# Idle matmuls in two waits, a chunk split in halves, and reordered level and gate steps in a decoder layer

### What does this kernel compute?

```python
def mixer(x, w_in, fox_fb, gla_a_up, gla_a_b, gla_norm_g, w_branch, w_out):
    (fq, fk, fv, ff, gq, gk, gv, ga, gr, mq, mk, mv, gates) = jnp.split(x @ w_in, SPLIT_POINTS, axis=-1)
    y_fox = forgetting_attention(heads(fq, FOX_HEADS), heads(fk, FOX_HEADS), heads(fv, FOX_HEADS), ff + fox_fb)
    log_a = jax.nn.log_sigmoid((ga @ gla_a_up + gla_a_b).astype(F32)) / GLA_TAU
    o_gla = gated_linear_attention(heads(gq, GLA_HEADS), heads(gk, GLA_HEADS), heads(gv, GLA_HEADS),
                                   heads(log_a, GLA_HEADS))
    y_gla = head_rms_norm(o_gla, gla_norm_g) * jax.nn.silu(gr)
    y_moba = block_sparse_attention(heads(mq, MOBA_HEADS), heads(mk, MOBA_HEADS), heads(mv, MOBA_HEADS))
    ys = jnp.stack([y_fox, y_gla, y_moba], axis=2)
    up = jnp.einsum('bsnc,ncd->bsnd', ys, w_branch)
    g = jax.nn.sigmoid(gates.reshape(B, S, N_BRANCH, D_MODEL))
    return jnp.sum(g * up, axis=2) @ w_out

x = layer_norm(ALPHA * x + mixer(...)) ; x = layer_norm(ALPHA * x + moe(x))
# moe: top 4 of 32 experts per token, clamped SwiGLU, weighted sum
```

### What does the change do?

TensorE issues 16 matmuls on a zeroed tile before the first projection tile and 11 on constants after `route_ready`, all into bank 0, with no reader. Chunk 1 is loaded and split in two halves, and the tile `GQ` waits for the first half alone. In `EARLY`, level 0 moves behind tile FK + 1 and every later level by one step. In the attention, `carry(3)` moves behind the score of step 1 and the gate columns of that step; the gate columns of step 2 come right after it, and every later stretch of gate columns one step earlier.

```diff
-EARLY = [("mt", SMALL), ("mt", GQ), ("mt", GK), ("decay", 0), ("mt", FQ), ("mt", FQ + 1), ("mt", FK), ("level", 0),
-         ("mt", FK + 1), ("level", 1), ("tok", 0), ("tok", 1), ("level", 2), ("tok", 2), ("tok", 3), ("level", 3),
-         ("tok", 4), ("tok", 5), ("level", 4), ("tok", 6), ("tok", 7), ("level", 5), ("mt", MQ), ("level", 6),
-         ("mt", MQ + 1), ("level", 7), ("mt", MK), ("mt", MK + 1), ("carry", 0), ("tok", 8), ("carry", 1), ("tok", 9),
+EARLY = [("mt", SMALL), ("mt", GQ), ("mt", GK), ("decay", 0), ("mt", FQ), ("mt", FQ + 1), ("mt", FK), ("mt", FK + 1),
+         ("level", 0), ("tok", 0), ("tok", 1), ("level", 1), ("tok", 2), ("tok", 3), ("level", 2), ("tok", 4), ("tok", 5),
+         ("level", 3), ("tok", 6), ("tok", 7), ("level", 4), ("mt", MQ), ("level", 5), ("mt", MQ + 1), ("level", 6),
+         ("mt", MK), ("level", 7), ("mt", MK + 1), ("carry", 0), ("tok", 8), ("carry", 1), ("tok", 9),
          ("tok", 10), ("carry", 2)] + [("tok", n) for n in range(11, 16)]
 POOL_MIX = ()
 UNITS = 2 * HEADS * TT
...
         assert small_at[0] <= nc.sbuf_usable_end, (small_at[0], nc.sbuf_usable_end)
 
         w_r = at("w_r", [P, KT, E], F32, D0 + 16384)
+        zeros = at("zeros", [P, 4 * P], BF16, D0 + 12288)
         onehot_s = at("onehot_s", [P, TT * TOPK, P], F32R, C0)
         unused = at("unused", [P, E], F32, C0 + 19456)
         logits = at("logits", [P, TT, E], F32, C0 + 20992)
...
                 s = c % RAW_MIX
                 if c >= RAW_MIX:
                     sp.wait_ge(m_lo, c - RAW_MIX + 1)
-                sp.dma_start(raw[s][:, :], wmix[c]).then_inc(mix_in[s], 16)
+                if c == 1:
+                    sp.dma_start(raw[1][:, 0:D], wmix[1][:, 0:D]).then_inc(half_in, 16)
+                    sp.dma_start(raw[1][:, D:CW], wmix[1][:, D:CW]).then_inc(mix_in[1], 16)
+                else:
+                    sp.dma_start(raw[s][:, :], wmix[c]).then_inc(mix_in[s], 16)
                 if c == 1:
                     for to, src in ((cst[:, :], cf[:, 0:3 * P + 17]), (cst_b_in[:, :], cb)):
                         sp.dma_start(to, src).then_inc(cst_in, 16)
...
                 c, j = chunk_of(mt)
                 if ks[0] == 0:
-                    weights(c)
+                    if mt == GQ:
+                        pe.wait_ge(early_lo, 6)
+                    else:
+                        weights(c)
                     if mt >= 4:
                         pe.wait_ge(proj_read, mt - 3)
                 for k in ks:
                     if mt == SMALL:
-                        pe.wait_ge(x_lo, k // 2 + 1)
+                        pe.wait_ge(early_lo, k // 2 + 2)
                     o = (j * KT + k) * P
                     last = split3(bank[mt % 4][:, :], w_hi[c % 2][:, o:o + P], w_lo[c % 2][:, o:o + P],
                                   xT_hi[:, k, :], xT_lo[:, k, :], k == 0, k == KT - 1)
...
                             last = transpose(bank[6 + i][:, t * P:(t + 1) * P], y_gla[:, t, i * P:(i + 1) * P])
                 last.then_inc(carry_pe, 1)
 
+            def keep_running(n, lhs, rhs):
+
+                for _ in range(n):
+                    pe.matmul(bank[0][:, :], lhs, rhs, start=True, stop=True)
+
+            pe.wait_ge(early_lo, 1)
+            keep_running(16, zeros[:, 0:P], zeros[:, :])
             for kind, n in EARLY:
                 if kind == "mt":
                     columns(n)
...
             pe.wait_ge(pool_ready, 2)
             pe.wait_ge(y_scaled, 1)
             for s in range(FILL_STEPS):
-                if s == 1:
-                    carry(3)
                 if s < UNITS:
                     branch, h, qt = unit(s)
                     if s >= 2:
...
                     pe.matmul(bank[4 + s % 2][:, qt * P:n], ident_b, causal, start=False, stop=True,
                               skip_group_check=True).then_inc(score_done, 1)
                 if s == 1:
-                    columns(*fill(s))
+                    columns(*fill(1))
+                    carry(3)
+                    columns(*fill(2))
                     pe.wait_ge(yT_lo_ready, 2)
                 if 1 <= s <= UNITS:
                     u = s - 1
...
                     for kt in range(unit(u)[2] + 1):
                         last = transpose(bank[6][:, kt * P:(kt + 1) * P], probs[u % 2][:, kt * P:(kt + 1) * P])
                     last.then_inc(pT_done, 1)
-                if s != 1:
-                    columns(*fill(s))
+                if s != 1 and s + (s > 0) < FILL_STEPS:
+                    columns(*fill(s + (s > 0)))
                 if 2 <= s < UNITS + 2:
                     u = s - 2
                     branch, h, qt = unit(u)
...
             pe.wait_ge(route_ready, 1)
+            keep_running(11, ident_b, cst_b[:, 0:4 * P])
             pe.wait_ge(first.gathered, 16)
             for h in range(2):
                 transposes4(first, bank[7 - h], x_rows, 512 * h)
...
             def high(c):
 
+                if c == 1:
+                    act_e.wait_ge(half_in, 16)
+                    A(w_hi[1][:, 0:D], raw[1][:, 0:D], ACT.Copy).then_inc(early_hi, 1)
+                    act_e.wait_ge(mix_in[1], 16)
+                    A(w_hi[1][:, D:CW], raw[1][:, D:CW], ACT.Copy).then_inc(m_hi, 1)
+                    return
                 act_e.wait_ge(mix_in[c % RAW_MIX], 16 * (c // RAW_MIX + 1))
                 if c >= 2:
                     act_e.wait_ge(used, mix_free(c))
...
             high(0)
             for h in range(4):
                 act_e.wait_ge(x_in[h], 16)
-                A(xT_hi[:, 2 * h:2 * h + 2, :], xT_in[:, 2 * h:2 * h + 2, :], ACT.Copy).then_inc(x_hi, 1)
+                A(xT_hi[:, 2 * h:2 * h + 2, :], xT_in[:, 2 * h:2 * h + 2, :], ACT.Copy).then_inc(early_hi, 1)
             high(1)
             for kind, n in EARLY:
                 if kind == "mt":
...
             def low(c):
 
+                if c == 1:
+                    dve.wait_ge(early_hi, 5)
+                    TTO(w_lo[1][:, 0:D], raw[1][:, 0:D], w_hi[1][:, 0:D].bitcast(F32), ALU.subtract).then_inc(early_lo, 1)
+                    dve.wait_ge(m_hi, 2)
+                    TTO(w_lo[1][:, D:CW], raw[1][:, D:CW], w_hi[1][:, D:CW].bitcast(F32), ALU.subtract).then_inc(m_lo, 1)
+                    return
                 dve.wait_ge(m_hi, c + 1)
                 if c - 1 in POOL_MIX:
                     dve.wait_ge(m_lo, c)
...
                 TTO(q_dec[n % 2][:, :], g_q[:, :], ratio[:, :], ALU.mult)
                 TTO(k_dec[n % 2][:, :], g_k[:, :], ratio[:, :], ALU.mult).then_inc(qk_ready, 1)
 
+            dve.memset(zeros[:, :], 0.0).then_inc(early_lo, 1)
             low(0)
             for h in range(4):
-                dve.wait_ge(x_hi, h + 1)
+                dve.wait_ge(early_hi, h + 1)
                 TTO(xT_lo[:, 2 * h:2 * h + 2, :], xT_in[:, 2 * h:2 * h + 2, :], xT_hi[:, 2 * h:2 * h + 2, :].bitcast(F32),
-                    ALU.subtract).then_inc(x_lo, 1)
+                    ALU.subtract).then_inc(early_lo, 1)
             low(1)
             for kind, n in EARLY:
                 if kind == "decay":
```

More of the change, by code:

```diff
@@ L291, in build_kernel @@
         ln2_in, acc_in, out_done = sem("ln2_in"), [sem(f"acc_in{t}") for t in range(TT)], sem("out_done")
-        m_hi, m_lo, x_hi, x_lo = sem("m_hi"), sem("m_lo"), sem("x_hi"), sem("x_lo")
+        m_hi, m_lo, early_hi, early_lo = sem("m_hi"), sem("m_lo"), sem("early_hi"), sem("early_lo")
         used, first_tile, token_tile, proj_read = sem("used"), sem("first_tile"), sem("token_tile"), sem("proj_read")
@@ L315, in build_kernel @@
         extra_in, extra_step, extra_ready = sem("extra_in"), sem("extra_step"), sem("extra_ready")
-        end_step, gather_begun, extra_hot, extra_table = (
-            sem(n) for n in ("end_step", "gather_begun", "extra_hot", "extra_table"))
+        end_step, half_in, gather_begun, extra_hot, extra_table = (
+            sem(n) for n in ("end_step", "half_in", "gather_begun", "extra_hot", "extra_table"))
         experts_done, end_var, end_std, end_ready, token_step, token_ready, end_sum = (
```

### What does the profiler show before the change?

One profiled execution on the slowest core, in us unless ns is written; L12 is line 12 of the kernel. 1 busy time (PEld: TensorE's weight loads), 2 busy tenths in 40 slices (PEclk: granted clock), 3 DMA queues, 4 the chain that ended last, 5 costly groups with the idle time before them and its releaser, 6 DMA issues.

```text
span 1627.4 us, 22373 instructions
## 1 busy us (share of the span) xinstructions
PE 1565.8 (96%) x7488; PEld 1252.0 (77%) x7488; DVE 1332.8 (82%) x1150; ACT 1027.7 (63%) x895; POOL 400.0 (25%) x310
## 2 busy tenths in 40 slices
PE   7899999999969999999999999999999999999996
PEld 5677666887858888888888888888888788888883
DVE  4653333546569999999999999999999999999996
ACT  4433434332247777777777777777777777777771
POOL 3000000000004422224432223442222443222330
PEclk9999999999979999999999999999999999999999
DMA  8122011225369999999999999999999999999953
GB/s 304 56 76 78 27 52 52 104 102 201 164 257 386 393 405 392 391 391 368 387 366 387 384 387 380 372 372 380 384 383 383 375 377 375 385 382 385 379 178 130
DMA packets 76400, 477.04 MB, mean 293 GB/s; under 512 B 12744, under 2 KB 14232, under 8 KB 23320
## 3 DMA queue, kind: packets, MB, share of 16 engines
q1 hardware_dynamic: 66136, 451.81, 70.7%
q0 software_dynamic: 10224, 24.68, 6.4%
HBM read 463.78 MB, written 23.67 MB: 300 GB/s over the span
## 4 chain that ended last, share of the span: by engine, by line
PE 89%; DVE 6%; ACT 3%; issue 1%; DMA 1%; SPq 0%; ACTq 0%; POOL 0%; POOLq 0%; DVEq 0%
PE bank L821 15%; PE bank L823 14%; PE bank L825 14%; PE bank L835 7%; PE bank L838 7%; PE bank L836 7%; PE bank L570 5%; PE bank L572 5%; PE bank L571 5%; PE bank L575 4%; PE bank L712 1%; PE bank L688 1%; ACT w_hi L985 1%; PE bank L810 1%; DVE scoreT L1311 1%
## 5 line engine op out<-in xcount | busy, mean ns | idle before, releaser
L1425 DVE TENSOR_TENSOR w_lo<-raw,w_hi 128x2048 fp32r<-128x2048 f32 x384 | 865.7, 2286 | 42.4 <-ACT w_hi L1123 41.1
L1123 ACT ACTIVATE w_hi<-raw 128x2048 fp32r<-128x2048 f32 x384 | 731.6, 1914 | 109.8 <-PE bank L825 103.7
L821 PE MATMUL bank<-w_hi,xe_hi 128*128 128x512 f32 x1024 | 412.5, 403 | 1.8 <-DVE w_lo L1425 1.8
L823 PE MATMUL bank<-w_lo,xe_hi 128*128 128x512 f32 x1024 | 400.3, 391 | 0.0
L825 PE MATMUL bank<-w_hi,xe_lo 128*128 128x512 f32 x1024 | 316.5, 390 | 0.0
L821 PEld LDWEIGHTS bank<-w_hi,xe_hi 128*128 128x128 f32 x1024 | 192.8, 188 | 52.4 <-issue 16.1
L1693 POOL COPY six_now<-row_ix 128x1 int32 (+1 forms) x31 | 64.3, 2075 | 661.1 <-ACT y_sb L1161 661.1
L825 PEld LDWEIGHTS bank<-w_hi,xe_lo 128*128 128x128 f32 x1024 | 192.5, 188 | 41.9
L823 PEld LDWEIGHTS bank<-w_lo,xe_hi 128*128 128x128 f32 x1024 | 193.1, 189 | 36.2
L835 PE MATMUL bank<-w_hi,aT_hi 128*128 128x512 f32 x512 | 199.3, 389 | 1.5 <-DVE aT_lo L1491 1.5
L836 PE MATMUL bank<-w_lo,aT_hi 128*128 128x512 f32 x512 | 199.2, 389 | 0.0
(11 more groups left out here) (225 smaller groups left out, 1825.1 us busy)
## 6 DMA issues: line engine op xcount, KB each, us to landing
raw<-in_wexp SPq DMA_DIRECT2D x384, 1024.0 KB, 8.0
raw<-in_wmix SPq DMA_DIRECT2D x29, 1024.0 KB, 4.8
bias_row<-bias_scratch SPq DMA_DIRECT2D x192, 3.0 KB
xT_in<-in_xT SPq DMA_DIRECT2D x4, 512.0 KB, 7.2
x<-in_x SPq DMA_DIRECT2D x1, 2048.0 KB, 7.7
x_scratch<-x SPq DMA_DIRECT2D x4, 512.0 KB, 5.8
end_x<-acc_scratch SPq DMA_DIRECT2D x4, 512.0 KB, 5.0
out<-ln_t SPq DMA_DIRECT2D x4, 512.0 KB, 2.6
```

The lines of the kernel that those rows point to most:

```text
L821: pe.matmul(banks[b][:, :], xe_hi[:, k, :], w_hi[s][:, cols[b]], start=half == 1 and k == 0, stop=False)
L823: pe.matmul(banks[b][:, :], xe_hi[:, k, :], w_lo[s][:, cols[b]], start=False, stop=False)
L1123: A(w_hi[j % 4][:, :], raw[j][:, :], ACT.Copy).then_inc(first.hi, 1)
L1425: TTO(w_lo[j % 4][:, :], raw[j][:, :], w_hi[j % 4][:, :].bitcast(F32), ALU.subtract)\
```

### How long did it take before?

| | before |
|---|---|
| median of 3 runs (lowest to highest) | 1630.62 us (1627.91 to 1630.88) |
| the profiled execution: its time, its span | 1629.21 us, 1627.4 us |
| mean granted TensorE clock | 0.986 of full speed |
| TensorE matmul busy | 1565.8 us (96%) |
| VectorE, ScalarE, GpSimd busy | 1332.8, 1027.7, 400.0 us |
| moved by DMA | 477.04 MB, mean 293 GB/s |
| TensorE's share of the chain that ended last | 89% |

### Faster or slower?

Run time stayed within half a per cent, down by 0.23%.

| | before | after |
|---|---|---|
| median (lowest to highest) | 1629.18 us (1627.38 to 1631.73), 12 runs | 1626.05 us (1623.50 to 1628.14), 12 runs |
| ratio after to before, 95% interval | | 0.9977 [0.9969, 0.9986] |
| the profiled execution: time, span | 1629.21, 1627.4 us | 1626.44, 1624.6 us |
| mean granted TensorE clock | 0.986 | 0.988 |
| TensorE matmul busy | 1565.8 us | 1572.0 us |

The account below looks back on a forecast made before the run. TensorE was taken to bound the kernel. Start 2.8, levels 4, y_gla 3.5 and gather 2 summed to 12.3 us saved, giving 1619 us, range 1613 to 1625.

Parts of the forecast that it names:

- what is gained early should reach the end: Whole kernel: from about 500 us on nothing is altered, so what is gained earlier should reach the end.
- somewhat less if a clock drops again: Whole kernel: the summed gain of 12.3 us would be somewhat smaller if a clock drops again.
- The start, 2.8 us: First projection tiles: idle matmuls raise the clock before x, chunk 1's half is split just in time; second tile 2.8 us earlier.
- The levels, 4 us: Level matmuls that waited 7.6 us for VectorE's masked copies: one step later gives the copies more cover, net 4 us.
- The new wait for chunk 4: Before the first token tile: TensorE waits about 3 us, as VectorE must split chunk 5 ahead of level 0.
- y_gla, 3.5 us: Attention: a gate stretch of about 2 us fills the 3.6 us wait; faster transposes and matmuls follow; net 3.5 us.
- The gather, 2 us: After the 6.5 us wait, eight transposes and first matmuls run at fast clock: 2 us, if eleven matmuls raise it.

### Why was the prediction wrong?

The direction was right and the size was not: 12.3 us were forecast, to 1619 us in a range of 1613 to 1625, and 3.1 us were measured (1629.18 to 1626.05, ratio 0.9977 [0.9969, 0.9986]).

**The main cause.** The step that failed is the claim that what is gained early should reach the end. It was argued from the stages after 500 us, which are unaltered; the attention between, from 160 to 300 us, is not. TensorE fills the time between attention steps with gate matmuls, 24 to a tile, in stretches of 9, 9 and 6. Moving the transposes of `y_gla` brought every stretch forward by one step, and so the stretch of 6 instead of one of 9 came to stand ahead of the transposes that wait for VectorE after a weight split. Three waits grew by 0.7 us each (1.13 to 1.80, 0.75 to 1.42, 1.50 to 2.19), and the granted clock fell to 1.2 GHz behind the first of them and behind another wait, of 1.3 us (0.6 before), for the low half of `yT`. The lead over the kernel before went from 7.6 us at unit 5 of the attention to 2.2 at the last unit, and from 7.2 to 3.2 and 7.5 to 3.5 in the traces of two other kernels with the new pattern. With nothing but the cut of the gate tiles altered, so that the short stretch fell in its old step, the waits were 1.13, 0.73 and 1.49 us again, no fall came, the lead stayed at 7.3 us to the last unit, and the kernel took 0.9954 [0.9940, 0.9967] of the time before: about 3.7 us less than the changed one, worked out as (0.9977 - 0.9954) x 1629, or 2.7 us by the two medians, which come from different sessions. With the whole attention part undone it took 0.9964 [0.9950, 0.9978]: the part cost as much as it brought, or more.

The profiled execution ended 2.8 us ahead, 9.5 short of the forecast. Of these, 5.4 were lost in the attention; 1.9 were never gained in the start and the levels, 0.8 at `y_gla` and 1.1 at the gather, and 0.3 went between the attention and the gather. The forecast did allow for "somewhat less if a clock drops again"; the two drops in the attention, with the longer waits ahead of them, took 4.5 us.

**The start, 2.8 us.** The idle matmuls were to bring TensorE to its fast clock before x arrives. In the profiled execution the second tile began 2.6 us earlier and the step after two more tiles 2.7, but by luck: in the traces of four variants of the changed kernel that share this start it was 1.0 to 1.2 us at that later step. TensorE stands still for 2.2 to 3.6 us between the last idle matmul and x, and in these four about eight of the first 13 real matmuls took 0.63 us, at 1.2 GHz. Little of the difference was left where the attention began: the lead there was 4.9 us in the profiled execution and 3.4 to 4.7 in the four.

**The levels, 4 us.** Mis-sized. Start and levels were to give 6.8 us together and gave these 3.4 to 4.9. The new wait for chunk 4 was foreseen and is 2.97 us long; that the clock would fall behind it was not, and 14 matmuls ran at 0.43 instead of 0.23 us, 6 to 13 in three other traces. Two of these traces enter this tile within 0.1 us of each other: with 13 slow matmuls the lead where the attention began was 3.4 us, with 6 it was 4.6. With 13 idle matmuls in the wait the tile ran at full clock and the lead was 4.7 us, only 0.1 more than with 6 slow ones, since the next level then waited 1.04 us for VectorE's copy. So VectorE's chain of copies, products and weight splits, which now splits two chunks ahead of the first copy, limits the levels when the slow spell is short, and TensorE's clock when it is long, as in the changed kernel's profiled execution, where the next level started 1.9 us after the copy it needs. In the time of the kernel the bridged wait does not show (0.9971 [0.9960, 0.9982]).

**y_gla, 3.5 us.** Near: the wait went from 3.6 to 1.0 us, and the lead grew by 2.7 us from the first unit to unit 5, with the short stretch in its old step too. Part of it is the clock: with the old order of the attention the lead grew by 1.5 us as well, as the transposes behind the same wait of 3.6 us took 1.09 us there and 1.97 in the kernel before. By these traces the new order alone is worth 1.2 to 2.7 us.

**The gather, 2 us.** Failed, though the eleven idle matmuls did raise the clock and the eight transposes took 1.09 instead of 1.94 us. The clock fell again after the gaps of 0.8 and 0.98 us around them, and the lead grew by 0.9 us only. In three other traces, one of them with 18 idle matmuls instead of 11, the clock held, the first expert's matmuls ran at 0.23 us, and 1.7 us more were gained; in two of them the gaps were there too (0.5 and 0.98, 1.17 and 0.98 us), so the gaps alone do not explain the fall. In all three 1.1 to 2.8 us were lost again in the same expert, where the clock fell at a later wait and a new wait of 1.4 to 1.5 us for bias rows appeared. The kernel with 18 took 0.9993 [0.9984, 1.0003]. From the end of the mixer to the second of the two activations `glu_s` of that expert the five traces show between 1.2 us gained and 0.5 us lost, not 2.

**What stays open.** Which of the falls comes in an execution differs from trace to trace, so the price of one is read from single traces: between units 8 and 12, a longer wait without a fall took 0.7 us of the lead and one with a fall 2.2 to 2.3. Chance reaches the end of the kernel as well: from the second `glu_s` of the first expert to that of the last the lead is constant within 0.3 us in all five traces, and in the last expert the four variants lose another 1.3 to 1.6 us, as the clock falls behind waits of 0.91 and 1.49 us that are just as long, and followed by no fall, in the traces of the kernel before and of the changed one. Why the kernel with 18 idle matmuls at the gather came out, if anything, slower than the changed one is not shown beyond its one trace. The Trainium skill, "TensorE: Matmul & The Clock Gate", Part 1, says that the window in which TensorE's activity is watched is free-running and does not reset when a kernel starts. The traces fit this, without proving it: the same 16 idle matmuls at 1.22 us took 5.44, 6.39, 6.11, 5.12 and 6.17 us in five kernels. The same part of the Trainium skill has a matmul of 512 columns start every 427 ns cold and 216 ns warm. Here it is 0.43 and 0.23 us, the latter a little more than the figure of the Trainium skill.

### What carries over to other kernels?

When a filler between dependent steps is moved, look at the length of each piece that lands in front of each wait, not only at the sum: a piece of 6 matmuls where one of 9 stood took back what the whole move had won. Follow a gain from one stage through each later stage with its own row in the trace, and expect a chain on another engine (here VectorE's copies) or a later load to take it back. Idle matmuls that end before the data arrive kept the clock up in some executions only (one of five at the start, two of four at the gather), and what they win counts only if what follows can use the earlier start. A gain of a few microseconds that hangs on the clock needs more than one trace.

### What did the runs show of the hardware?

Waits of TensorE far shorter than those that cost the clock before (3.6 and 4.2 us) were followed by a fall to 1.2 GHz: in the three traces with the new pattern of stretches, 1.80 us at unit 7's transposes in two and 1.3 us at the wait for the low half of `yT` in two. In the same places waits of 1.13 and 0.6 us were followed by none in the three traces with the old pattern of stretches. In the last expert waits of 0.91 and 1.49 us, equal within 0.01 us in all six traces, were followed by a fall in four and by none in two. A still stand of 3.16 us ahead of x did not cost the clock in the changed kernel, and one of 2.43 us did in the kernel with the old attention (first matmul 0.47 and 0.77 us). So the length of a wait alone does not tell whether the clock falls.
